# Summing the last expert combine on the PE: identity and diagonal gate matrices in place of two vector passes per tile

### What is the reference?

```python
xp = xp + hier_moe(rmsnorm(xp, norm_ffn[layer]), ...)   # two experts a row: gate0*y0 + gate1*y1
...
y_prompt = rmsnorm(xp, norm_final)
y_sample = rmsnorm(xs, norm_final)
# rmsnorm: x * rsqrt(mean(x*x) + 1e-6) * g
```

### Which lines change?

The last combine (layer 1) leaves DVE. Layer 0 keeps its own.

- DVE, `gate_diagonals`: after the experts it makes ten 128 by 128 matrices, the identity times a column of gates, for five tiles and two experts, into `dg` (in `dw`), and raises `s_dg`.
- PE, `last_sums`: once `s_moe[1]` is up, it puts the identity times `x` into two banks a tile, for four tiles. Then for each tile, when its `cb` is there, it adds the two diagonals times the two expert rows. Tile 4 uses the banks of tile 0, and waits until tile 0 has been normed.
- ACT, `square`: squares each half of the sum from its bank, adds the two halves by an Identity with a bias, takes the root.
- DVE, `norm_tile`: multiplies from the banks, in two halves of 512 columns.

```diff
+        dg = dw[:, :, :, :].rearrange("p e c n -> p (e c n)")[:, 0:2 * NT * P].rearrange("p (j k n) -> p j k n", j=NT, k=2)
...
+        s_dg, s_ys, s_sqh = sem("gate_diagonals"), sem("rows_summed_in_banks"), sem("half_squares")
+        sum_bank = lambda j, hf: ps[2 * (j % 4) + hf]
...
             def square(n, j, before):
                 if n == 0:
                     act.wait_ge(s_xl[j], 16)
+                elif n < 4:
+                    act.wait_ge(s_res, before)
+                if n == 4:
+                    r = ROWS[j]
+                    act.wait_ge(s_ys, j + 1)
+                    for hf, col in enumerate((j, 40 + j)):
+                        act.activation(junk[0:r, hf * 512:hf * 512 + 512], sum_bank(j, hf)[0:r, :], ACT.Square, scale=D ** -0.5,
+                                       accum_out=st[0:r, col:col + 1]).then_inc(s_sqh, 1)
+                    act.wait_ge(s_sqh, 2 * j + 2)
+                    act.activation(st[0:r, j:j + 1], st[0:r, 40 + j:41 + j], ACT.Identity, bias=st[0:r, j:j + 1]).then_inc(s_ssq, 1)
                 else:
...
+                if n == 4:
+                    for hf in range(2):
+                        cols = slice(hf * 512, hf * 512 + 512)
+                        ins = dve.scalar_tensor_tensor(row(n, j)[0:r, cols], sum_bank(j, hf)[0:r, :], st[0:r, 14 + j:15 + j],
+                                                       gain[0:r, cols], ALU.mult, ALU.mult)
+                    ins.then_inc(s_h, 1)
+                    return
...
+            def gate_diagonals():
+                dve.wait_ge(s_gud, 2 * PAIRS)
+                for j in range(NT):
+                    for k in range(2):
+                        ins = dve.tensor_scalar(dg[:, j, k, :], ident, gates[:, j, k:k + 1], None, ALU.mult)
+                ins.then_inc(s_dg, 1)
...
             experts(1)
-            norm(4, lambda j: combine(1, j))
+            gate_diagonals()
+            norm(4, lambda j: None)
...
+            def last_sums():
+                pe.wait_ge(s_moe[1], 1)
+                pe.wait_ge(s_res, 25)
+
+                def stream(j):
+                    r = ROWS[j]
+                    for hf in range(2):
+                        pe.matmul(sum_bank(j, hf)[0:r, :], ident[0:r, 0:r], x[0:r, j, hf * 512:hf * 512 + 512], start=True, stop=False)
+
+                for j in range(4):
+                    stream(j)
+                pe.wait_ge(s_dg, 1)
+                for j in range(NT):
+                    r = ROWS[j]
+                    if j == 4:
+                        pe.wait_ge(s_h, 4 * NT + 1)
+                        stream(j)
+                    pe.wait_ge(s_cl[j], 32)
+                    for hf in range(2):
+                        for k in range(2):
+                            ins = pe.matmul(sum_bank(j, hf)[0:r, :], dg[0:r, j, k, 0:r], cb[0:r, j, k, hf * 512:hf * 512 + 512],
+                                            start=False, stop=(k == 1))
+                    ins.then_inc(s_ys, 1)
```

More of the change, by code:

```diff
@@ L677, in square @@
                     act.wait_ge(s_xl[j], 16)
-                else:
-                    act.wait_ge(s_res, before)
-                act.activation(junk[0:ROWS[j], :], x[0:ROWS[j], j, :], ACT.Square, scale=D ** -0.5,
-                               accum_out=st[0:ROWS[j], j:j + 1]).then_inc(s_ssq, 1)
+                elif n < 4:
[8 more added lines that the diff above has]
+                    act.activation(st[0:r, j:j + 1], st[0:r, 40 + j:41 + j], ACT.Identity, bias=st[0:r, j:j + 1]).then_inc(s_ssq, 1)
+                else:
+                    act.activation(junk[0:ROWS[j], :], x[0:ROWS[j], j, :], ACT.Square, scale=D ** -0.5,
+                                   accum_out=st[0:ROWS[j], j:j + 1]).then_inc(s_ssq, 1)
                 act.wait_ge(s_ssq, NT * n + j + 1)
@@ L1786, in _ @@
             experts(1)
+            def last_sums():
[19 more added lines that the diff above has]
+                    ins.then_inc(s_ys, 1)
+            last_sums()
 _INS = ["x_prompt", "x_sample", "cache_k", "cache_v", "cache_idx_k", "state_pool", "norm_mix", "norm_ffn", "norm_final",
```

### What does the profiler show before the change?

One profiled execution on the slowest core, in us unless ns is written; L12 is line 12 of the kernel. 1 busy time (PEld: TensorE's weight loads), 2 busy tenths in 40 slices (PEclk: granted clock), 3 DMA queues, 4 the chain that ended last, 5 costly groups with the idle time before them and its releaser, 6 DMA issues.

```text
span 1128.3 us, 12511 instructions
## 1 busy us (share of the span) xinstructions
PE 923.2 (82%) x4500; PEld 514.9 (46%) x4500; DVE 362.2 (32%) x906; ACT 274.0 (24%) x580; POOL 184.5 (16%) x260
## 2 busy tenths in 40 slices
PE   6999989999929987878756999999569978878750
PEld 4566545455524433233315789978434433333220
DVE  3048994444350111011029164423521110011017
ACT  4132234455411111011124432312211111011012
POOL 0000710000011221111102433330012210110110
PEclk9999998999959999899986999999679999889885
DMA  8210133400388999999966322055669999999926
GB/s 271 83 60 1 59 116 131 176 19 19 129 319 354 367 421 421 421 421 418 419 251 187 108 60 94 22 213 205 252 268 411 366 424 421 422 420 419 387 107 235
DMA packets 65784, 279.18 MB, mean 247 GB/s; under 512 B 14813, under 2 KB 21853, under 8 KB 39242
## 3 DMA queue, kind: packets, MB, share of 16 engines
q1 hardware_dynamic: 55946, 259.67, 58.4%
q0 software_dynamic: 9792, 18.90, 4.5%
HBM read 269.27 MB, written 26.03 MB: 262 GB/s over the span
## 4 chain that ended last, share of the span: by engine, by line
PE 59%; DMA 23%; DVE 6%; POOL 4%; ACT 4%; issue 3%; SPq 1%; POOLq 0%; ACTq 0%; DVEq 0%
DMA ring<-in_moe_w_up 20%; PE bank L1650 16%; PE bank L1368 12%; PE bank L1357 8%; PE bank L1332 5%; PE bank L1755 5%; PE bank L1663 4%; PE bank L1416 3%; PE bank L1480 1%; PE bank L1548 1%; POOL mid L550 1%; SPq L367 1%; DMA ring<-y_rows 1%; PE bank L1515 1%; PE bank L1770 1%
## 5 line engine op out<-in xcount | busy, mean ns | idle before, releaser
L1650 PE MATMUL bank<-ring,mid 128*64 128x512 f32 x992 | 249.5, 660 | 57.3 <-DMA ring<-in_moe_w_up 53.4
L1650 PEld LDWEIGHTS bank<-ring,mid 128*64 128x64 f32 x992 | 84.3, 151 | 219.3 <-issue 205.7
L655 ACT ACTIVATE mid<-bank 128x512 f32<-128x512 f32 (+6 forms) x182 | 84.6, 508 | 259.3 <-PE bank L1663 124.1
L1332 PE MATMUL bank<-con,mid 128*128 128x128 f32 (+2 forms) x614 | 96.3, 296 | 47.3 <-DVE mid L968 31.0
L1663 PE MATMUL bank<-ring,mid 128*64 128x512 f32 x496 | 113.3, 597 | 18.6 <-issue 12.9
L1332 PEld LDWEIGHTS bank<-con,mid 128*128 128x128 f32 (+2 forms) x614 | 78.9, 179 | 93.6 <-issue 49.4
L1234 DVE TENSOR_TENSOR mid<-mid,bank 128x256 f32<-128x256 f32 x32 | 13.5, 421 | 312.4 <-ACT mid L861 312.4
L1368 PE MATMUL bank<-dw,hT 128*128 128x402 f32 (+1 forms) x384 | 104.9, 457 | 0.6 <-PE bank L1368 0.6
L861 ACT ACTIVATE mid<-bank 128x256 f32<-128x256 f32 x32 | 12.3, 384 | 287.4 <-PE bank L1650 287.4
L1368 PEld LDWEIGHTS bank<-dw,hT 128*128 128x128 f32 (+1 forms) x384 | 57.2, 176 | 41.2 <-issue 6.9
L1663 PEld LDWEIGHTS bank<-ring,mid 128*64 128x64 f32 x496 | 39.0, 136 | 71.5 <-issue 71.5
(11 more groups left out here) (209 smaller groups left out, 1166.1 us busy)
## 6 DMA issues: line engine op xcount, KB each, us to landing
ring<-in_moe_w_gate SPq DMA_DIRECT2D x62, 1024.0 KB, 11.8
ring<-in_moe_w_up SPq DMA_DIRECT2D x62, 1024.0 KB, 15.4
ring<-in_moe_w_down SPq DMA_DIRECT2D x62, 1024.0 KB, 17.7
dw<-in_gm_w_in SPq DMA_DIRECT2D x4, 2048.0 KB, 19.6
ring<-y_rows SPq DMA_DIRECT2D x8, 1024.0 KB, 8.0
dw<-in_par_w_in SPq DMA_DIRECT2D x4, 1608.0 KB, 8.9
dw<-in_par_w_out SPq DMA_DIRECT2D x2, 2048.0 KB, 8.3
hT<-in_moe_w_down SPq DMA_DIRECT2D x4, 1024.0 KB, 13.5
```

Of the source, the lines that this page charges most:

```text
L655: return act.activation(dst, src, ACT.Copy, scale=scale)
L1332: return pe.transpose(dst, src, ident[0:k, 0:k])
L1650: ins = pe.matmul(ps[2 + b][64 * k:64 * k + 64, :].rearrange("p (w n) -> p w n", w=2), xT[:, b, c, 64 * k:64 * k + 64], w[:, k, :, c, :], ...
```

### How fast was the old version?

| | |
|---|---|
| time, median of 3 runs | 1129.17 us (1127.53 to 1131.73) |
| time of the profiled execution | 1130.13 us |
| its span, first to last instruction | 1128.3 us |
| mean granted TensorE clock | 0.918 of full speed |
| busy: PE, DVE, ACT, POOL | 923.2, 362.2, 274.0, 184.5 us |
| from the start of the loads of `y_rows` to the end of the span | 1097.29 to 1128.3 us |

### Did it help?

About level: a run takes 0.42% more time than it did.

The changed kernel takes 1134.53 us (median of 14 runs, 1131.26 to 1140.28), the kernel before 1131.23 us beside it (14 runs, 1126.41 to 1135.69). The ratio is 1.0042, 95% interval 1.0028 to 1.0056: slower by 0.42%, some 4.8 us (the two medians alone lie 3.3 us apart, 0.29%, at the low end of the interval). The forecast was 5.8 us, or 0.51%. The interval holds the edge of 0.5% that the forecast lay on, so the two sides of it are not told apart; a gain is excluded.

What follows compares the result with a forecast made beforehand. DVE bound the last 22.8 us, after some 10 us waiting for POOL and transfers. PE from 1097.3 + 0.6, working 26.4 + 2.2, then 4.25: 5.8 us more, 1135.0 us on the median of 1129.17; range 1131.8 to 1139.

Steps and rivals of the forecast that it cites:

- The bound moved from DVE to PE, and PE's price is higher: Last combine: PE sets the pace at 5.2 us a tile, against 2.5 for DVE's two combines; 0.80 for this forecast.
- unpriced signals can only add: Signals between four engines lengthen the sum; reason for putting 0.46 of the forecast's 0.80 beyond 0.5%, 0.34 within.
- POOL held by the diagonals: DVE's ten diagonals delay POOL's last four steps by 0.6 us, bounds 0 and 2.9.
- 60 records at full clock: PE's 30 fp32 products are 60 records at 0.437 us, plus 0.15 for the last to leave: 26.4 us.
- spell of low clock: PE's sums begin at 1.2 of 2.4 GHz after its pause, costing 2.2 us, range 1.4 to 2.95.
- tail, ACT and DVE: Behind PE's last record, ACT's squares and root and DVE's last passes take 4.25 us.
- change of the stage: DVE ends at 1130.75 us against 1124.95, with the same last store behind it: 5.8 us more.
- The rival, which carried the block through all ten: POOL's last steps are held through all ten diagonals, 2.9 us: 8.1 us more, 1137.3; chance 0.07.
- no loss: PE's clock does not fall, or is back before the first sums: 3.6 us more, 1132.8; chance 0.06.
- low to the end: PE's clock stays low through all 60 records, 52 us in place of 28.6: 1159; chance 0.01.
- The rival with table loads: ACT's Identity needs another function table than the root, two loads a tile, ACT becomes the bound: 1140; chance 0.03.
- The faster rival: A PE product with the identity or a diagonal takes one record, not two: 5.7 us earlier, 1123.5; chance 0.03.

Runs made afterwards that it cites:

- e3: Changed kernel without the second expert's diagonal products (20 of 60 records); from the last down product's start to the end 36.9 us, against 44.5.
- e1: Changed kernel with twelve extra, discarded identity records on PE while it waits for POOL; from the last down product's start to the end 42.8 us, against 44.5.
- e5: Changed kernel with identity products of tiles 0 to 2 before POOL's signal, tile 3's issued three times; last down product's start to end 41.1 us.
- e6: Changed kernel with early identity products, tile 4 combined on DVE and loaded second; last down product's start to end 37.5 us, ratio 0.9983 to the kernel before.
- e8: Changed kernel with early identity products, three extra ones, tile 4 on DVE and loaded third; last down product's start to end 36.4 us, ratio 0.9978 to the kernel before.
- e4: Changed kernel with identity products of tiles 0 to 2 issued ahead of the wait for POOL; last down product's start to end 42.5 us, against 44.5.

### Why was the prediction right, step by step?

**The bound moved from DVE to PE, and PE's price is higher.** Right. The chain holds 27.9 us of PE where it held 22.8 of DVE, and e3 shows that each record taken away shortens the end by its own length, until DVE is the bound again. The sentence that sets 2.5 us of DVE for a tile against 5.2 of PE tells only part of it: DVE's 22.8 us held the norms too, 4.6 us a tile, and these now run beside PE. The sum counted this, as it put the whole of PE's work and one tile's tail against the whole 22.8.

**The terms.** The sum was 1.2 us too long, and every part of this can be placed. No term was missing; all four were too large, so the reason given for leaning beyond 0.5% (unpriced signals can only add) did not hold.

| term, us | predicted | measured | off by |
|---|---|---|---|
| POOL held by the diagonals | 0.6 | 0.23 | -0.4 |
| 60 records at full clock | 26.4 | 26.2 (e1) | -0.2 |
| spell of low clock | 2.2 | 1.7 | -0.5 |
| tail, ACT and DVE | 4.25 | 4.2 (1123.92 to 1128.09) | -0.1 |
| change of the stage | +5.8 | +4.6 | -1.2 |

**POOL and the diagonals.** The step held in kind: POOL was blocked. Its size was at the low end, for two reasons that the profile shows. The ten took 2.04 us, 0.20 apart, and not 2.9, as operations of 0.28 overlap. And POOL got in between them: its four steps lost 0.07 to 0.14 us each. The Trainium skill's rule (SBUF — State Buffer, Who interferes with whom) gives the port pair that VectorE and GpSimd share to whoever issues first, for the whole instruction, and blocks the other fully. The trace agrees so far that no step of POOL lost more than one operation of 0.28 us; ten short ones in a row did not lock POOL out. The rival, which carried the block through all ten, would have given 8.1 us and falls.

**The clock.** It had fallen and came back once, as the forecast had it; the other two cases, no loss and low to the end, fall. The size depends on the execution: 3.4 us at 1.2 GHz in the profile after, 5 us in e3, which cost 1.7 us and some 2.6 (1.7 and the 0.9 above). The trace before has two sizes as well: up products that started at the low level took 8.48 to 8.66 us in three places and 9.52 to 10.04 in five, in place of 7.09 (the forecast counted six of the eight). The 2.2 is a mean between the two sizes that no place had; that the profile after met the smaller one is luck.

**ACT.** The rival with table loads falls: there is no load between square, Identity and root: Identity and root stand 0.33 us apart (1125.23, 1125.56 in the chain), and the only table load of the stage comes before them all, at 1091.20. That agrees with the Trainium skill (ScalarE: Activation LUTs, Table sets), which has identity as filler in every set.

**The edge of 0.5%.** I put 0.57 on slower by more than that and 0.40 on less. The measured 0.42% is on the second side, the interval reaches over both, so which side was right is not known. What decided was the sum of two small terms, POOL and the clock, both taken from the middle of their bounds.

**The faster rival.** It falls: all 30 products came as 60 records.

### What carries over to other kernels?

Moving a sum to an idle PE pays only if what PE does behind the last thing waited for, with one tile's tail, is shorter than all that the other engine does there, which is more than the passes that are moved. Here DVE took 22.8 us from the first landing on, combines and norms. With the identity products early, PE's 44 records behind the landing (18.9 us at 0.429) and the tail (4.2) are 23.1: no gain, as e5 shows. The 32 records of four tiles (13.7) and the tail are 17.9, and e6 to e8 have a shorter stage, though the waits for loads took a part back. Idle time in front of the wait is worth using (identity products that need no loaded data), and it also keeps the clock up for what follows; but each such step makes the next bound, here the loads, show.

A tile with few rows costs as much as a full one, on PE (0.43 us a record for 64 rows too) and, in the kernel before, on DVE (1.27 us for 64 rows, 1.28 for 128):

```profile
1118.35 1.27 DVE L1265 SCALAR_TENSOR_TENSOR x<-ring,gates,x 64x1024 f32<-64x1024 f32 x1
```

So what e6 to e8 show is that dividing the tiles between the two engines shortens the stage; that the short tile is the one to leave to DVE was not tested.

### What did the runs show of the hardware?

- The granted clock can fall within a pause or only behind it. In the change it fell within the 5.5 us in which PE waited for POOL (0.55 in 1092.30:1096.00). In e4, with a pause of 2.9 us, it was 1.00 through the pause and 0.52 in the 3.2 us of work behind it. In e6, with a pause of 3.4 us, it still was 0.99 in the first 1.4 us of work and 0.50 in the 3.4 us after that. e4 and e6 paid the same: 15.67 us for 32 records that take 13.90 at 1.00.
- A three-operand DVE pass over 512 columns takes 0.745 us with a bank as one input (two in 1.41), where I had taken 0.68 from a two-operand one:

```profile
L979 DVE SCALAR_TENSOR_TENSOR mid<-bank,st,gain 128x512 f32<-128x512 f32 x8 | 5.6, 745 | 0.1
```

- With a small load put second (512 KB), PE could start on the first landing, of a 1 MB load, at 14.51 us into the stage (e6) in place of 14.04 (e4, small load last) and 14.11 (e8, third); one execution of each.
